# Which experts' weights stand outside the ring in the odd layer of a mixture-of-experts backbone

## The chip, the cores and the metric

The kernel runs on one core of one Trainium2 chip, in one launch. The metric is the device time of that launch in microseconds (us), lower is better. TensorE's matmuls are called PE here, its weight loads PEld, VectorE DVE, ScalarE ACT, GpSimd POOL and SyncE SP.

## What is computed

Two trunk layers run over 256 latent tokens and 256 context tokens of width 1024, in float32. Each layer is a mixer (attention and convolution) and then a hierarchical mixture of experts. The change lies in the mixture of experts of the second, odd layer, which works on the 256 latent tokens alone:

```python
def hierarchical_moe(t, wg, bg, we, be, w1, w3, w2):
    ...
    top_p, top_i = lax.top_k(jax.nn.softmax(e_logit, axis=-1), TOP_K)
    ...
    def add_expert(acc, p):
        w1_e, w3_e, w2_e, c_e = p
        hidden = jax.nn.silu(t @ w1_e) * (t @ w3_e)
        return acc + c_e[:, None] * (hidden @ w2_e), None
```

There are 32 experts in 4 groups. A token picks one group and two experts in it. Each expert has three matrices, w1 and w3 (1024 x 256) and w2 (256 x 1024), of 1 MiB each, so a layer reads 96 MiB of expert weights.

## The kernel before

**The order of the work.** The program for each engine is written out by hand, with semaphores between the engines. After the mixer, the router sorts the tokens by expert; POOL then gathers up to 64 rows of an expert at a time from DRAM, and scatters the results back to DRAM. PE goes through the experts 0 to 31 in order. The unit is `step` (line 1263), here called the step of expert e:

1. T: the gathered rows of expert e + 1 are turned (L1171);
2. Hd: the hidden values of expert e - 1 are turned (L1213);
3. U(e): the up products with w1 and w3 of expert e (`up`, L1203);
4. `more` (line 1235): if expert e has more than 64 rows, the whole chain of gathering, turning, up, hidden and down is run once more for each further block of 64. In the odd layer only expert 9 has such an extra block. Its rows are fetched by POOL (L2779), and PE waits through the chain, since nothing else of its program may overtake;
5. the down product with w2 of expert e - 1 (`down`, L1229).

**Where the weights stand.** There is a ring of 12 places in SBUF, each of 1 MiB, one weight each (`RING`, line 44). All weights that the kernel streams go through it, in order. SP issues the loads, two of 512 KiB for each place (`in_ring`, line 746, with the transfers at L744). Before it fills a place again, it waits until PE has given back the weight that stood in it (`slot_given_back`, line 689): load n waits for the release of load n - 12. PE gives back w1 and w3 of expert e with the first matmul of the down product that ends step e, and w2 of expert e - 1 with the first turn of the next step (`used`, line 1260; `freed`). In the ring, the weights stand in the order of use, which is w1 and w3 of e, then w2 of e - 1 (`order_of_use`, line 305).

Eight further weights of each layer stand in spare places (`SPARE`, line 291): SBUF that holds something else in the mixer and is free by the time of the experts. A spare place is filled once for the layer, in the mixer's last part or during routing, and takes no part in the ring. So 88 of the odd layer's 96 weights go through the ring. `SPARE[l]` maps (expert, matrix) to the number of the place: 0 and 1 are halves of `RAB`, 2 is `G`, 3 is `BIASF`, 4 is `mod_rows`, 5 is `RM`, 6 is the context's half of `X`, and `PIECES` is a place put together from eight small ones.

**SP's order in the odd layer** (`experts`, line 731): ring loads 0 to 11 and the spare loads are issued in turn while the mixer runs, each spare load as soon as the wait in front of it lets it. The last of them, place 5 and the second part of the pieces, follow the routing (`routed`). Then SP goes on with ring load 12 and all others, limited by the releases alone. After the last ring load it loads the final norm's row, waits for POOL's scatters of the first 30 experts, and loads their results back (`pairs_back`).

**Loops.** The 32 experts are 8 groups of `PER_LOOP` = 4. PE and SP write out the first `PEELED` groups one by one, since an expert with a spare place needs its own addresses; the groups from there to the seventh are a hardware loop (`Fori`), and the last group is written out again. A spare place can so only be used by an expert of a written-out group. ACT, DVE and POOL loop over groups 1 to 6 in any case. `ring_place` (line 319) gives the place of a weight within its group for the loop.

The last two experts' results are added by PE directly (`late_results`, L1327 and L1332), DVE adds the others as they come back (L2420) and the final norm follows.

Of the kernel before, what the change touches and what calls it, by code (L numbers as in the profile page):

```python
# [45 lines left out]
PER_LOOP = 4  # L46
# [236 lines left out]
def summed_slots(at):  # L283
# [5 lines left out]

PIECES = 7  # L290
SPARE = {0: {(1, 2): 3, (2, 2): 0, (4, 2): 4, (5, 2): 1, (7, 2): 2, (8, 2): 5, (10, 0): PIECES},
         1: {(1, 2): 6, (3, 2): 4, (4, 2): 0, (6, 2): 1, (7, 2): 3, (9, 2): 2, (10, 0): PIECES, (11, 0): 5}}
PIECES_FILLED = {0: 16 * 4, 1: 16 * 6}
MOE_SLOTS = [3 * EXPERTS - len(SPARE[l]) for l in (0, 1)]
LAST_GROUP = EXPERTS // PER_LOOP - 1
PEELED = 3

LATE = (EXPERTS - 2, EXPERTS - 1)
LATE_TILES = (1, 0)
# [18 lines left out]

def ring_place(l, i, q, k):

    g = i if isinstance(i, int) else PEELED
    return IN_RING[l].index((PER_LOOP * g + q, k)) - RING * g


# [4 lines left out]
def trunk(nc, A):  # L329
# [5 lines left out]
    with ctx:  # L335
# [276 lines left out]
        def extra_counts(eng, l, i):  # L612

            word = eng.value_load(extra_i[0:1, l, i:i + 1] if isinstance(i, int) else
                                  extra_i[0:1, l, bass.ds(i, 1)], min_val=0, max_val=4095)
            return [(word >> (3 * q)) & 7 for q in range(PER_LOOP)]
# [68 lines left out]
        def _(sp):  # L685
# [45 lines left out]
            def experts(l):  # L731
# [14 lines left out]
                def in_ring(i, q, k):  # L746
                    s = base + ring_place(l, i, q, k)
                    if isinstance(i, int):
                        slot_given_back(i * RING + s)
                    else:  # L750
                        sp.wait_ge(ring_free, i * RING + (s - RING + 1 - sum(k < base for k in by_vector)))
                    weight(ring[:, s % RING, :], landed[s % RING], i, q, k)
# [73 lines left out]
                else:  # L826
                    in_pieces((pieces[1][3], 0, 3, 1), (PR[:, 1, :], 1, 0, 2), (wr, 1, 2, 2))
                for e, k in ahead:
                    if e < PER_LOOP * PEELED and (e, k) != (PER_LOOP * PEELED - 1, 2):
                        in_ring(e // PER_LOOP, e % PER_LOOP, k)  # L830
                with sp.Fori(PEELED, LAST_GROUP) as i:
                    for q in range(PER_LOOP):
                        in_ring(i, q, 0)
                        in_ring(i, q, 1)
                        in_ring(i, q - 1, 2)
# [55 lines left out]
            for b in range(4):  # L891
                columns(A["even_w_out"][0], b, rows="tiles")
            experts(0)
            for i, (_, _, b) in enumerate(ODD_BLOCKS):
                if i == 2:
# [6 lines left out]
            for b in range(4):  # L902
                columns(A["odd_w_out"][0], b, rows="tiles")
            experts(1)
            sp.wait_ge(stored, 64)


        @block.tensor
        def _(pe):
# [246 lines left out]
            def experts(l):  # L1156
# [19 lines left out]
                def weight(i, q, k, wait=True):  # L1176
                    if isinstance(i, int) and (PER_LOOP * i + q, k) in SPARE[l]:
                        n = SPARE[l][PER_LOOP * i + q, k]
                        if wait:
                            pe.wait_ge(spare_landed[n], spare_filled(l, n))  # L1180
                        return pieces[l] if n == PIECES else spare[n]
                    s = base + ring_place(l, i, q, k)
                    if wait:
                        pe.wait_ge(landed[s % RING], (i + (s // RING + 1)) * 32)
                    return ring[:, s % RING, :]
# [77 lines left out]
                def step(i, q, count):  # L1263

                    T(*job_after(i, q, 1))
                    Hd(i, q - 1)
                    U(i, q)
                    if isinstance(i, int) and (i, q) == (LAST_GROUP, 1):
                        pe.wait_ge(late_ready, l + 1)
                    more(i, q, count)  # L1270
                    used(i, q, (0, 1))
                    Dn(i, q - 1)
                    used(i, q - 1, (2,))
# [74 lines left out]
                used(0, 0, (0, 1))  # L1348
                for q in range(1, PER_LOOP):
                    step(0, q, c[q])  # L1350
                for i in range(1, PEELED):
                    c = extra_counts(pe, l, i)
                    for q in range(PER_LOOP):
                        step(i, q, c[q])
                with pe.Fori(PEELED, LAST_GROUP) as i:
                    c = extra_counts(pe, l, i)
                    for q in range(PER_LOOP):
                        step(i, q, c[q])
# [41 lines left out]
            for c in range(NCH):  # L1400
                g = c % 4
# [136 lines left out]
            slot_rows(0, 0)  # L1538
            slot_rows(0, 1)
            experts(0)  # L1540


# [123 lines left out]
            first_turned(1)  # L1666
            slot_rows(1, 1)
            experts(1)


# [1223 lines left out]
```

## Time and profile before

| | us |
|---|---|
| median of 3 runs | 1025.36 |
| lowest and highest | 1023.94, 1026.17 |
| the profiled execution, whole | 1025.34 |
| its span, first to last instruction | 1023.4 |

All times of the rows below are counted from the start of this span. The odd layer's experts begin on PE at 778.32 us, with U(0). In the profile a line number is that of `kernel.py`; `ring<-in_moe_w` is a load of an expert's weight into the ring; "idle before" and the name behind an arrow tell how long an engine stood still before a row and who ended that. The slices of the page are fortieths of the span, 25.6 us each.

### The profile page before, as it was taken

Reading aid. Unit: us, or ns where it says so; the run is one execution under the profiler, and the core shown is the slowest. Engines: PE = TensorE matmul, PEld = TensorE weight load, DVE = VectorE, ACT = ScalarE, POOL = GpSimd, SP = SyncE. Lnnn points to the kernel's source line nnn. Section 1 sums busy time; section 2 is a strip of 40 time slices with the busy share of each in tenths; the row PEclk is TensorE's granted clock in tenths of the full one; section 3 lists DMA queues with packets and bytes.
Section 4 is the critical chain, followed back from the end, with each engine's and each line's share of the span. In section 5 each row is a group of like instructions: output and inputs, shape, how many; then the busy total and the mean of one; then the engine's idle time right before and its main releaser. Section 6 shows DMA issues by size and latency. Waiting matters only on the chain.

```text
span 1023.4 us, 17388 instructions
## 1 busy us (share of the span) xinstructions
PE 948.2 (93%) x5919; PEld 599.5 (59%) x5920; DVE 401.5 (39%) x884; ACT 248.8 (24%) x538; POOL 211.6 (21%) x306
## 2 busy tenths in 40 slices
PE   5999999978998899997989899999988999998896
PEld 4444458545887455555555474877875554555553
DVE  3149495553846211110011379565344212222124
ACT  4220002444334222221222240032133111111112
POOL 1007500110001343332331100000003333333310
PEclk9999999998999999999999999999999999999999
DMA  9985555896507899999999999984558997999996
GB/s 356 321 259 180 164 174 208 274 321 223 202 34 259 292 399 406 405 406 406 408 405 407 344 362 394 290 315 118 192 183 294 401 399 283 396 405 403 404 406 244
DMA packets 129944, 315.80 MB, mean 309 GB/s; under 512 B 28988, under 2 KB 60756, under 8 KB 129861
## 3 DMA queue, kind: packets, MB, share of 16 engines
q1 hardware_dynamic: 114064, 295.87, 77.9%
q0 software_dynamic: 10800, 12.72, 3.6%
q10 hardware_dynamic: 4996, 6.09, 1.7%
q8 instruction: 54, 0.88, 0.3%
q14 instruction: 30, 0.24, 0.1%
HBM read 315.00 MB, written 22.31 MB: 330 GB/s over the span
## 4 chain that ended last, share of the span: by engine, by line
PE 76%; DMA 10%; DVE 5%; issue 3%; ACT 3%; SPq 2%; ACTq 0%; POOL 0%; POOLq 0%; DVEq 0%
PE ps L1203 19%; PE ps L1003 16%; DMA ring<-in_moe_w 10%; PE ps L1229 9%; PE ps L1055 8%; PE ps L1013 5%; PE ps L1171 3%; PE ps L946 2%; SPq L744 2%; PE ps L1213 2%; PE ps L1380 1%; PE ps L991 1%; PE ps L1474 1%; PE ps L1431 1%; PE ps L1562 1%
## 5 line engine op out<-in xcount | busy, mean ns | idle before, releaser
L1203 PE MATMUL ps<-ring,RT 128*64 128x256 f32 x2096 | 255.8, 393 | 23.4 <-DMA ring<-in_moe_w 19.4
L1203 PEld LDWEIGHTS ps<-ring,RT 128*64 128x64 f32 x2096 | 159.7, 141 | 92.3 <-issue 21.1
L1003 PE MATMUL ps<-RT,ring 128*128 128x512 f32 (+1 forms) x544 | 182.1, 493 | 1.1 <-DVE RT L2454 1.1
L1003 PEld LDWEIGHTS ps<-RT,ring 128*128 128x128 f32 x544 | 102.2, 190 | 77.2 <-issue 70.6
L2331 DVE TENSOR_TENSOR RT<-RT,ps 64x256 f32<-64x256 f32 x64 | 27.1, 423 | 269.4 <-ACT RT L1808 269.4
L1229 PE MATMUL ps<-ring,RT 128*64 128x512 f32 x424 | 100.4, 593 | 2.1 <-DVE RT L2337 1.7
L1808 ACT ACTIVATE RT<-ps 64x256 f32<-64x256 f32 x64 | 24.1, 377 | 253.5 <-PE ps L1203 253.5
L2496 DVE SCALAR_TENSOR_TENSOR RAB<-RM,chan,RAB 128x512 f32<-128x512 f32 x120 | 79.7, 741 | 0.0
L2751 POOL DMA_INDIRECT pair_out<-RH,sidx_all x62 | 62.8, 1013 | 55.4 <-POOL sidx_all L2748 52.7
L2727 POOL DMA_INDIRECT RH<-hrow,idx x7 | 7.7, 1103 | 299.8 <-DMA hrow<-RH 298.3
L2739 POOL DMA_INDIRECT RH<-hrow,sidx_all x56 | 59.2, 1057 | 49.4 <-POOL sidx_all L2736 49.4
L1171 PEld LDWEIGHTS ps<-const,RH 128*128 128x128 f32 x252 | 35.0, 209 | 48.0 <-issue 46.2
L1013 PE MATMUL ps<-ring,RT 128*128 128x256 f32 x256 | 56.0, 380 | 0.0
L1802 ACT ACTIVATE RT<-ps 128x512 f32<-128x512 f32 x64 | 38.2, 597 | 72.2 <-PE ps L1171 69.7
L1229 PEld LDWEIGHTS ps<-ring,RT 128*64 128x64 f32 x424 | 31.3, 137 | 40.0 <-issue 31.3
L1013 PEld LDWEIGHTS ps<-ring,RT 128*128 128x128 f32 x256 | 48.5, 190 | 8.1 <-issue 1.6
L1171 PE MATMUL ps<-const,RH 128*128 128x128 f32 x252 | 46.3, 308 | 1.8 <-DVE idx L2301 1.8
L2337 DVE COPY RT<-ps 128x128 f32<-128x128 f32 x64 | 18.6, 291 | 74.1 <-PE ps L1213 74.1
L1055 PE MATMUL ps<-ring,RT 128*128 128x256 f32 x192 | 43.1, 381 | 0.9 <-ACT RT L1676 0.9
L2865 POOL TENSOR_TENSOR RM<-RM,PR 128x512 f32<-128x512 f32 x4 | 28.4, 7115 | 74.6 <-ACT PR L1676 74.6
L2748 POOL COPY sidx_all<-idx 128x1 int32 (+1 forms) x62 | 11.4, 184 | 153.8 <-DVE RH L2361 71.1
L1055 PEld LDWEIGHTS ps<-ring,RT 128*128 128x128 f32 x192 | 36.0, 190 | 6.8 <-ACT RT L1676 1.2
(311 smaller groups left out, 1042.3 us busy)
## 6 DMA issues: line engine op xcount, KB each, us to landing
ring<-in_moe_w SPq DMA_DIRECT2D x354, 512.0 KB, 12.9
ring<-in_w_mod SPq DMA_DIRECT2D x96, 512.0 KB, 9.5
ring<-in_odd_w_in SPq DMA_DIRECT2D x24, 512.0 KB, 9.5
ring<-in_even_w_in SPq DMA_DIRECT2D x20, 512.0 KB, 9.0
ring<-in_even_w_out SPq DMA_DIRECT2D x8, 512.0 KB, 8.3
RAB<-in_moe_w SPq DMA_DIRECT2D x8, 512.0 KB, 6.6
RAB<-pair_out SPq DMA_DIRECT2D x8, 512.0 KB, 7.8
ring<-in_odd_w_out SPq DMA_DIRECT2D x8, 512.0 KB, 7.8
```

The costliest lines, as they stand in the source:

```text
L1003: mm = pe.matmul(bank, w[:, c, P * ft:P * (ft + 1)], moving[:, c, :], start=(c == 0), stop=(c == NCH - 1))
L1013: mm = pe.matmul(bank[:, BLK * i:BLK * (i + 1)], chunk_of(c, t), w[:, c, :], start=(c == 0), stop=(c == NCH - 1))
L1055: mm = pe.matmul(bank[:, BLK * (b % 2):BLK * (b % 2 + 1)], source[:, c % 4, P * t:P * (t + 1)], w[b][:, c, :], start=(c == 0 and b % 2 == ...
L1171: mm = pe.transpose(ps[:, b, P * j:P * (j + 1)], XG[:, q % 4, j:512:4], ident)
L1203: mm = pe.matmul(bank[CAP * k:CAP * (k + 1), 0:BLK], xt(c), rows_at(w[k], c), start=(c == 0), stop=(c == NCH - 1))
L1229: mm = pe.matmul(bank[CAP * k:CAP * (k + 1), :], ht(f), w[:, D * f + 512 * k:D * f + 512 * (k + 1)], start=(f == 0), stop=(f == 1))
L1802: act.activation(XT[:, b, :, :, :].rearrange("p j a s -> p (j a s)"), ps[:, bank, :], ACT.Copy).then_inc(xT_ready, 1)
L2331: dve.tensor_tensor(HID[:, b, :], SA[:, b, :], ps[CAP:P, 2 + b, 0:BLK], ALU.mult).then_inc(hid_ready, 1)
L2496: return dve.scalar_tensor_tensor(out=out, in0=z, scalar=chan[:, ct, k:k + 1], in1=out, op0=ALU.mult, op1=ALU.add)
L2739: pool.indirect_dma_start(out=XG[:, q % 4, :], out_offset=None, in_=hrow[l], in_offset=bass.IndirectOffsetOnAxis(ap=GIDX[q % 4], axis=0), ...
L2751: pool.indirect_dma_start(out=pair_out[l], out_offset=bass.IndirectOffsetOnAxis(ap=SIDX[b], axis=0), in_=YS[:, b, :], in_offset=None, boun ...
L2865: pool.tensor_tensor(z, z, SG[:, ct % 2, :].rearrange("p (s t) -> p s t", s=2), ALU.mult).then_inc(gated_in, 1)
```

## The change

In the odd layer, the eight spare places are given to other weights. Before, they held w2 of experts 1, 3, 4, 6, 7 and 9 and w1 of 10 and 11. Now each of experts 8 to 15 has one: w2 of 8, 9, 10, 11, 13 and 14 and w1 of 12 and 15. Which weight goes into which place follows the order in which SP fills the places; when each is filled is unchanged. Since experts 12 to 15 now need their own addresses, the odd layer writes out four groups in place of three, on PE and on SP. The even layer keeps its places and its three groups.

```diff
 SPARE = {0: {(1, 2): 3, (2, 2): 0, (4, 2): 4, (5, 2): 1, (7, 2): 2, (8, 2): 5, (10, 0): PIECES},
-         1: {(1, 2): 6, (3, 2): 4, (4, 2): 0, (6, 2): 1, (7, 2): 3, (9, 2): 2, (10, 0): PIECES, (11, 0): 5}}
+         1: {(8, 2): 6, (9, 2): 4, (10, 2): 0, (11, 2): 1, (12, 0): PIECES, (13, 2): 3, (14, 2): 2, (15, 0): 5}}
...
-PEELED = 3
+PEELED = {0: 3, 1: 4}
...
-    g = i if isinstance(i, int) else PEELED
+    g = i if isinstance(i, int) else PEELED[l]
     return IN_RING[l].index((PER_LOOP * g + q, k)) - RING * g
...
                 for e, k in ahead:
-                    if e < PER_LOOP * PEELED and (e, k) != (PER_LOOP * PEELED - 1, 2):
+                    if e < PER_LOOP * PEELED[l] and (e, k) != (PER_LOOP * PEELED[l] - 1, 2):
                         in_ring(e // PER_LOOP, e % PER_LOOP, k)
-                with sp.Fori(PEELED, LAST_GROUP) as i:
+                with sp.Fori(PEELED[l], LAST_GROUP) as i:
...
-                for i in range(1, PEELED):
+                for i in range(1, PEELED[l]):
                     c = extra_counts(pe, l, i)
                     for q in range(PER_LOOP):
                         step(i, q, c[q])
-                with pe.Fori(PEELED, LAST_GROUP) as i:
+                with pe.Fori(PEELED[l], LAST_GROUP) as i:
```

Counted from 0, the ring loads of the changed layer are, for w1, w2 and w3 of an expert e written e.1, e.2 and e.3: load 12 is 4.3, then 3.2, 5.1, 5.3, 4.2, 6.1, 6.3, 5.2, 7.1, 7.3, 6.2; 23 and 24 are 8.1 and 8.3, 25 is 7.2, 26 and 27 are 9.1 and 9.3, then come 10.1, 10.3, 11.1, 11.3; 32 is 12.3, then 13.1, 13.3, 12.2, 14.1, 14.3, 15.3; 39 and 40 are 16.1 and 16.3, 41 is 15.2. From load 39 on, up to the last, load 87, both kernels have the same list; load 76 is 28.3 and load 85 is 31.3.

## Rows read from the trace of the kernel before

**Rows 1.** The page, the span in 40 slices: the DMA engines' busy tenths.

```profile
DMA  9985555896507899999999999984558997999996
```

**Rows 2.** PE's waits, 770 to 1024 us: us in total, times, longest.

```profile
PE ps L1203 <- DMA ring<-in_moe_w: 9.0, 8, 1.7
...
PEld ps L1203 <- DMA ring<-in_moe_w: 3.1, 2, 1.7
```

**Rows 3.** PE's order of time: U(7), U(8), U(9), first matmul of U(10), U(16), U(21).

```profile
823.39 3.67 PE L1203 MATMUL ps<-ring,RT 128*64 128x256 f32 x32
...
829.76 3.67 PE L1203 MATMUL ps<-ring,RT 128*64 128x256 f32 x32
...
836.14 3.67 PE L1203 MATMUL ps<-ring,RT 128*64 128x256 f32 x32
...
851.79 0.43 PE L1203 MATMUL ps<-csilu,RT 128*64 128x256 f32 x1
...
890.07 3.67 PE L1203 MATMUL ps<-ring,RT 128*64 128x256 f32 x32
...
921.97 3.67 PE L1203 MATMUL ps<-ring,RT 128*64 128x256 f32 x32
```

**Rows 4.** PE's order of time, later: U(22), U(25), U(28), U(31).

```profile
929.32 3.67 PE L1203 MATMUL ps<-ring,RT 128*64 128x256 f32 x32 [0.90 <-DMA ring<-in_moe_w]
...
953.36 5.36 PE L1203 MATMUL ps<-ring,RT 128*64 128x256 f32 x32 [1.69 <-DMA ring<-in_moe_w]
...
977.12 5.36 PE L1203 MATMUL ps<-ring,RT 128*64 128x256 f32 x32 [1.63 <-DMA ring<-in_moe_w]
...
1001.07 3.67 PE L1203 MATMUL ps<-ring,RT 128*64 128x256 f32 x32 [0.33 <-DMA ring<-in_moe_w]
```

**Rows 5.** Stretches: length, busy times, granted clock, DMA share, GB/s.

```profile
784.00:840.00 56.00, 55.81 (x409) 32.36 (x408) 11.96 (x26) 9.23 (x20) 22.72 (x37) 1.00 1.03 395
840.00:850.00 10.00, 7.69 (x52) 4.14 (x54) 1.83 (x4) 1.21 (x3) 0.00 (x0) 1.00 0.51 197
850.00:860.00 10.00, 10.00 (x74) 5.78 (x72) 2.39 (x5) 1.57 (x3) 5.76 (x9) 1.00 0.89 317
860.00:880.00 20.00, 20.00 (x150) 11.54 (x148) 4.22 (x9) 2.92 (x6) 7.66 (x14) 1.00 1.02 381
880.00:927.00 47.00, 47.00 (x340) 26.57 (x336) 10.26 (x22) 7.20 (x15) 18.18 (x29) 1.00 1.03 406
927.00:1001.00 74.00, 63.70 (x426) 38.79 (x424) 14.96 (x35) 9.25 (x19) 19.38 (x32) 0.95 1.03 404
```

**Rows 6.** SP: its wait between 836 and 852, and the loads issued behind it.

```profile
SPq L744 <- PE ps L1229: 13.7, 1, 13.7
...
850.13 3.14 SPq L744 DMA_DIRECT2D ring<-in_moe_w  x6
```

**Rows 7.** Loads (L744) issued at 784.5 to 784.9, 830 to 840, 840 to 852, 900 to 910.

```profile
DMA to landing us min/median/max: 5.1/5.6/6.2
...
DMA to landing us min/median/max: 7.8/9.8/12.2
...
DMA to landing us min/median/max: 3.7/5.5/8.0
...
DMA to landing us min/median/max: 15.1/15.6/17.1
```

**Rows 8.** The stretch around U(25), columns as in rows 5.

```profile
950.00:960.00 10.00, 8.31 (x50) 5.20 (x46) 1.41 (x3) 0.97 (x2) 2.46 (x4) 0.83 1.03 406
```

**Rows 9.** Gathers: expert 9's extra one (L2779); those issued from 880 to 920 (L2739).

```profile
DMA to landing us min/median/max: 6.4/6.4/6.4
...
DMA to landing us min/median/max: 5.8/5.9/6.6
```

**Rows 10.** Order of time at the end: SP's loads of the results, DVE's first use.

```profile
1003.19 1.75 SPq L854 DMA_DIRECT2D RAB<-pair_out  x4
...
1010.04 1.53 DVE L2420 SCALAR_TENSOR_TENSOR X<-RAB,small,X 128x512 f32<-128x512 f32 x2
```

## The prediction

> **What bounds the kernel now.** I read the page first, then the odd layer's expert stage, where the change acts. The page's DMA slices read 9 tenths from slice 30 on, with one 7 among them: nearly full, too coarse to say whether DMA or PE sets the end, but not without a hole [rows 1]. The list of who waited for whom, from 770 us on, does: PE stood 9.0 us in 8 waits (and its weight loads 3.1 us in 2) for weights in the ring [rows 2]. All of it lies late. PE's order of time shows the up products U(e) of consecutive experts starting 6.38 us apart, but for one at expert 9, up to U(21) at 921.97; the first wait for a weight is before U(22), and from there to U(31) at 1001.07 most steps are as long as the DMA makes them [rows 3, 4]. So from 922 on the weights are late, and the end is the arrival of the last ones plus a tail of 22.3 us that no load enters (1023.4 less 1001.07).
>
> When the DMA sets the end, what counts is where it stood still before. The table by stretches shows it: about 400 GB/s from 784 to 840 and 404 to 406 after 880, but 197 from 840 to 850, 317 from 850 to 860 and 381 from 860 to 880 [rows 5]. Against 405 GB/s that is 2.08 + 0.88 + 0.48 = 3.44 MB not moved, or **8.5 us** of a saturated DMA. The reason stands in SP's rows: before the load issued at 850.13 it waited 13.7 us for the product that gives a place back [rows 6]. The ring was full. Experts 1 to 11 take eight weights from spare places, so they give back few ring places, and then expert 9 runs its extra block: U(9) starts at 836.14 and U(10) at 851.79, 15.65 us instead of 6.38 [rows 3].
>
> **The change part by part.** *Places.* All 88 ring loads and 8 spare loads remain, with the same bytes and issue points; only which weight each holds changes. Experts 0 to 7 now use the ring alone and give back 3 places per step, experts 8 to 15 give back 2.
>
> First the DMA's pace. The first refill, load 12, is issued at 784.5 and its second half lands 6.2 us after its issue at 784.9, at 791.1 [rows 7]. Load 85, the second of expert 31, releases U(31) at 1001.07, after a last wait of 0.33 us for the DMA [rows 4]. That is 73 loads in 210.0 us; less the 8.5 standing still, **2.76 us a load**.
>
> *Does PE starve early?* The early experts lose their head start. U(8) needs load 24: 791.1 + 12 x 2.76 = 824.2 against 829.76, and U(9) load 27: 832.5 against 836.14 [rows 3]; earlier experts have more, since three loads take 8.28 us and a step 6.38, so that the slack shrinks by 1.9 from one expert to the next. The least slack is 3.6 us, so I cost it at nothing. Cover gone, a wait there would lengthen no load queue: the DMA keeps moving, and PE has time to lose: 12.4 us now (the 9.0, and twice the 1.7 by which a U behind a wait, at a granted clock of 0.83 over its stretch, lasts 5.36 and not 3.67 us [rows 4, 8]), and still 5.4 after a gain of 7. So the bounds of this edit at the end are 0 and what a wait early exceeds 5.4 by.
>
> *Does the ring still fill?* At 829.76 loads 0 to 26 have landed (27 of them), and 23 places are released (16 of w1 and w3, 7 of w2): 4 wait in the ring, 8 are empty. For the kernel before, the same count gives 19 released, so 4 empty and two more at 833: 6 x 2.76 = 16.6 us of loads, done by 846, and then the standstill that the table shows. From there to U(16), at 890.07 [rows 3], 60.3 us let the DMA deliver 21.8 loads; experts 7 to 15 release 16 places in this time, so there is room for 8 + 16 = 24. The pause at expert 9 is bridged. The ring gets nearly full once, just before step 16 gives back two places at about 893.7: 50.1 landed, 39 released, 0.9 place left. There the DMA may run dry: a load put on an empty queue lands 3.7 us after its issue [rows 7], of which 1.4 is half a load's own moving, so 2.3 us a spell. Bounds: 0 (the ledger holds) and 4.6 (two spells). I take 1.5, between no spell and one, since even the lowest point leaves most of a place. From expert 16 on, 3 places come back every 6.38 us, 2.13 each against 2.76, and the ring can't fill again.
>
> Here a rule of the Trainium skill speaks against the change, since it makes lone loads dear: "DMA: Bandwidth & Descriptors", section "Anatomy of one DMA", gives a transfer (issued from gpsimd there, from SP here) about 2.0 us besides its bytes at 436 GB/s. By an estimate from that page, 512 KB alone land in 3.2 us, a dry spell costs 2.0, and the sum would be 0.2 better than mine; the trace has 3.7 on an empty queue, and the measurement decides.
>
> *Peeling.* Experts 12 to 15 leave the hardware loop on PE and SP. A peeled step takes 6.37 us (U(7) to U(8)) and a looped one (921.97 - 890.07) / 5 = 6.38 [rows 3], so 0, with bounds of a few hundredths of a us on either side for the four steps. ACT, DVE and POOL keep their programs; no queue is passed by a moved load.
>
> *Gathers.* Expert 9's extra gather is on PE's path and landed 6.4 us after its issue, while loads took 9.8 [rows 7, 9]; SP's queue will be deeper then. From 880 to 920 gathers landed in 5.9 us, where loads took up to 15.6 [rows 7, 9]: no dependence on depth, so 0; were it in proportion, 6.4 x 15.6 / 9.8 = 10.2, 3.8 us of the 5.4 that PE has spare.
>
> *What is late next.* Results come back through a scatter and SP's loads at 1003.19, and DVE takes them at 1010.04 [rows 10]. They hang on the down product of expert 29 and so on load 76 of U(28), which comes forward with the rest; nothing to add.
>
> **Sum.** 8.5 recovered less 1.5 = **7.0 us**. The profiled execution took 1025.34 (span 1023.4 and 1.9 around it), the median 1025.36, the same within 0.02: 1025.4 - 7.0 = **1018.4 us**.
>
> **Rivals.** *The ring fills in the new two-place stretch* and gives back most. For: 0.9 place left by my ledger, and each step there lets the DMA move 6.38 / 2.76 = 2.3 loads into 2 places. Against: 8 empty places at expert 8. Price: new idle of 4 to 8.5, so 1021 to 1025.4; it takes the loads to run 1 to 2.5 places ahead of my count.
>
> *Slower.* The same place, decided at expert 8: were the ring full when it starts, room would be 16 for 21.8 loads, 5.8 x 2.76 = 16 us idle instead of 8.5, the end 7.5 us later, 1033. Below 5.8 - 8.5 / 2.76 = 2.7 empty places the change loses. Against: loads would have to be 5 places, 15 us, earlier than 400 GB/s [rows 5] lets them.
>
> *A larger gain with PE as the bound.* If all DMA waits go, 12.4 us, 1013. The DMA can give only 8.5, so it needs faster loads too: unlikely.
>
> The rows show what a wait costs PE beyond itself: behind the waits of 1.69 and 1.63 us U took 5.36 us, and the granted clock of the first of these stretches was 0.83, so for part of it at the lower level of 1.2 GHz [rows 4, 8]. The Trainium skill, "TensorE: Matmul & The Clock Gate", section "Part 1: The HAM clock gate", has activity release a throttle that is on by default, so by it every wait that goes gives back the slow U too and this rival's 1013 would be the forecast if PE set the end; the trace agrees on the clock, but has the weights set the end.
>
> *No effect.* The time recovered goes to another wait, such as the returned results, taken right behind SP's loads [rows 10]. They come earlier unless the scatter doesn't; 1023.3 to 1027.4.
>
> **How the numbers follow.** A run of this kernel tells a difference from none at about 0.2%, 2 us. Forecast (new idle 0 to 4) 0.70, with 1016.5 to 1021 as its own range; ring fills 0.15, of which two thirds are still faster than 1023.3; no effect 0.06; slower 0.05; larger gain 0.04. Faster: 0.70 + 0.10 + 0.04 = 0.84. Same: 0.05 + 0.06 = 0.11. Slower: 0.05. The range runs from 1015.5 (all 8.5 us, and 1 us more in the first refills) to 1023.5; it leaves out no effect, slower, larger gain and the upper third of the ring's filling, 0.20 together.
>
> **What would show it.** Right: 840 to 860 at about 400 GB/s; SP with no wait of 13.7 us there; U(0) to U(10) at the same times as now; PE's first DMA wait four to six experts later than U(22) and the waits shorter in total; U(31) at about 994. Wrong: PE waiting for the ring before U(10); a stretch below 350 GB/s between 870 and 900; DMA full throughout, and the end unmoved.

## The result, and the profile after

| | us |
|---|---|
| median of 5 runs, changed kernel | 1018.10 (1017.16 to 1018.90) |
| median of 5 runs, kernel before | 1025.36 (1023.94 to 1026.17) |
| ratio, 95% interval | 0.9933 (0.9919 to 0.9948) |
| span of the profiled execution | 1016.3 (before 1023.4) |

The changed kernel is 7.3 us faster by the medians, 7.1 by the spans. The interval of the ratio allows 5.3 to 8.3.

First the stretches of the odd layer's expert stage in the changed kernel, which answer to [rows 5]. Columns as there: length, busy times of PE, PEld, DVE, ACT and POOL, the granted clock, the DMA share, GB/s.

```profile
784.00:840.00 56.00, 56.00 (x408) 32.56 (x406) 11.96 (x26) 9.37 (x19) 22.39 (x37) 1.00 1.02 386
840.00:850.00 10.00, 7.51 (x58) 4.19 (x56) 1.14 (x3) 1.35 (x3) 0.54 (x1) 1.00 1.03 403
850.00:860.00 10.00, 10.00 (x68) 5.35 (x66) 3.05 (x6) 1.57 (x3) 4.89 (x8) 1.00 1.03 410
860.00:880.00 20.00, 20.00 (x150) 11.54 (x148) 4.25 (x10) 2.92 (x6) 7.50 (x13) 1.00 1.03 405
880.00:927.00 47.00, 47.00 (x348) 27.14 (x346) 9.83 (x21) 6.83 (x14) 18.54 (x31) 1.00 1.03 402
927.00:994.00 67.00, 61.81 (x436) 36.34 (x433) 15.39 (x36) 9.64 (x20) 20.04 (x33) 1.00 1.03 404
```

The hole is gone. Where the kernel before moved 197, 317 and 381 GB/s, the changed one moves 403, 410 and 405, through the same pause of PE (the 7.51 us of PE in the second line). Nothing like the hole has come up elsewhere; the lowest line is now the first, 386 against 395 before.

The waits of PE, as in [rows 2], and the longest wait of SP for a release between 836 and 880 us, which answers to the 13.7 of [rows 6] (us in total, times, longest):

```profile
PE ps L1203 <- DMA ring<-in_moe_w: 3.8, 5, 1.5
...
PEld ps L1203 <- DMA ring<-in_moe_w: 0.7, 1, 0.7
...
SPq L744 <- PE ps L1229: 22.7, 5, 5.4
```

SP still waits for releases, but in waits of at most 5.4 us, and the DMA engines have loads queued through them. PE's waits for weights fell from 9.0 us in 8 to 3.8 in 5, and those of its weight loads from 3.1 in 2 to 0.7 in 1.

PE's order of time: U(0), U(1), U(8) and U(9), then every U that waits for a weight: U(27), U(28), U(29), U(30), U(31). They answer to [rows 3, 4].

```profile
778.53 6.60 PE L1203 MATMUL ps<-ring,RT 128*64 128x256 f32 x32 [1.13 <-DVE idx L2301]
...
786.60 3.67 PE L1203 MATMUL ps<-ring,RT 128*64 128x256 f32 x32
...
831.22 3.67 PE L1203 MATMUL ps<-ring,RT 128*64 128x256 f32 x32
...
837.59 3.67 PE L1203 MATMUL ps<-ring,RT 128*64 128x256 f32 x32
...
962.39 3.67 PE L1203 MATMUL ps<-ring,RT 128*64 128x256 f32 x32 [0.61 <-DMA ring<-in_moe_w]
...
970.35 3.67 PE L1203 MATMUL ps<-ring,RT 128*64 128x256 f32 x32 [1.52 <-DMA ring<-in_moe_w]
...
978.07 3.67 PE L1203 MATMUL ps<-ring,RT 128*64 128x256 f32 x32 [0.88 <-DMA ring<-in_moe_w]
...
988.50 3.81 PE L1203 MATMUL ps<-ring,RT 128*64 128x256 f32 x32 [0.59 <-DMA ring<-in_moe_w]
...
993.94 3.67 PE L1203 MATMUL ps<-ring,RT 128*64 128x256 f32 x32 [0.20 <-DMA ring<-in_moe_w]
```

The first late weight is that of U(27), five experts later than U(22), and U(31) starts at 993.94, 7.13 us earlier than before: that is the gain, and the tail behind it is as long as it was (1016.3 less 993.94 is 22.4). The first two lines show what did not go to plan: U(0) took 6.60 us in place of 5.36, so that everything up to U(9) runs 1.45 us later. SP's first refill moved with it:

```profile
785.96 8.58 SPq L744 DMA_DIRECT2D ring<-in_moe_w  x10
```

Before, it was issued at 784.51. From the first refill to U(31) the loads now take 993.94 - 785.96 = 207.98 us, before 1001.07 - 784.51 = 216.56: **8.58 us less**. Of this 1.45 is lost ahead of the loads, and 7.13 arrives at the end.

### The profile page after: what moved, and what is told of

Its sections match the earlier page's. It is cut to its first block, busy times and chain, and to the rows that moved or that the text cites. A ratio compares the mean times of both kernels' runs of the same rounds, so it can differ in the third digit from the quotient of the medians.

```text
span 1016.3 us, 17328 instructions
## 1 busy us (share of the span) xinstructions
PE 949.2 (93%) x5919; PEld 598.3 (59%) x5920; DVE 401.4 (40%) x884; ACT 248.8 (24%) x538; POOL 212.3 (21%) x306
## 4 chain that ended last, share of the span: by engine, by line
PE 77%; DMA 10%; DVE 5%; issue 3%; ACT 3%; SPq 1%; ACTq 0%; POOL 0%; POOLq 0%; DVEq 0%
PE ps L1203 19%; PE ps L1003 16%; PE ps L1229 9%; PE ps L1055 8%; DMA ring<-in_moe_w 8%; PE ps L1013 5%; PE ps L1171 3%; PE ps L946 2%; PE ps L1213 2%; PE ps L1380 1%; SPq L744 1%; PE ps L991 1%; PE ps L1431 1%; PE ps L1562 1%; PE ps L1458 1%
## 5 line engine op out<-in xcount | busy, mean ns | idle before, releaser
L1203 PE MATMUL ps<-ring,RT 128*64 128x256 f32 x2096 | 256.4, 394 | 16.1 <-DMA ring<-in_moe_w 12.2
L2739 POOL DMA_INDIRECT RH<-hrow,sidx_all x56 | 59.2, 1057 | 49.4 <-POOL sidx_all L2736 49.4
## 6 DMA issues: line engine op xcount, KB each, us to landing
ring<-in_moe_w SPq DMA_DIRECT2D x354, 512.0 KB, 12.9
```

Of the source, the lines that this page charges most:

```text
L1203: mm = pe.matmul(bank[CAP * k:CAP * (k + 1), 0:BLK], xt(c), rows_at(w[k], c), start=(c == 0), stop=(c == NCH - 1))
L2739: pool.indirect_dma_start(out=XG[:, q % 4, :], out_offset=None, in_=hrow[l], in_offset=bass.IndirectOffsetOnAxis(ap=GIDX[q % 4], axis=0), ...
```

## The experiments

The theory is the prediction's: the weights' arrival sets the end, the DMA stood still while the full ring waited for PE's pause at expert 9, and the places bridge that pause if they come behind it and not ahead of it. Its rivals: that writing out the fourth group is what helps; that it helps to spread the places one to an expert, wherever they are; that late places help by themselves, pause or not; that the gain is PE's. Every ratio is that of a kernel's time to the time of the kernel before, run beside it on the same chip; "by the ratio" turns its distance from 1, or from another ratio, into us.

### Four groups written out, places as before

```diff
-PEELED = 3
+PEELED = {0: 3, 1: 4}
```

This is the changed kernel with the old table of places.

> Four groups are written out, the spare places stay as before. Standstill theory (the loads set the end, and the change wins by the DMA no longer standing still around expert 9's extra block): nothing changes, 1025.4 within 1.5 us, 840 to 850 at about 197 GB/s again, SP waiting 13.7 us for a place. Rival, that the written-out code is part of the gain: 1021 to 1023.

Measured: 1026.78 us (1024.51 to 1028.14) against 1025.89 for the kernel before on the same chip, ratio 1.0010 (0.9998 to 1.0022). The stretches of this kernel, columns as above:

```profile
840.00:850.00 10.00, 8.28 (x54) 4.14 (x54) 1.79 (x4) 0.64 (x2) 0.62 (x1) 1.00 0.47 172
850.00:860.00 10.00, 10.00 (x80) 6.12 (x80) 2.01 (x5) 1.57 (x3) 5.49 (x11) 1.00 0.99 364
860.00:880.00 20.00, 20.00 (x148) 11.39 (x146) 4.22 (x9) 3.25 (x7) 8.21 (x13) 1.00 1.01 382
```

The hole is there as before, and SP's longest wait is 14.0 us. Writing out the group has no part in the gain; the table of places has all of it.

### The places at experts 0 to 7, one each

```diff
-         1: {(1, 2): 6, (3, 2): 4, (4, 2): 0, (6, 2): 1, (7, 2): 3, (9, 2): 2, (10, 0): PIECES, (11, 0): 5}}
+         1: {(0, 2): 6, (1, 2): 4, (2, 2): 0, (3, 2): 1, (4, 2): 3, (5, 2): 2, (6, 0): PIECES, (7, 0): 5}}
```

The change made the other way round: one place to an expert too, but ahead of the pause.

> One spare weight for each of experts 0 to 7 (w2 of 0 to 5, w1 of 6 and 7), three groups written out. Standstill theory: 2 places come back per step of 6.38 us from the start, while the DMA could fill 2.3, so the ring is full before expert 8 and the DMA stands about 0.9 us in each of some five steps more than before; from expert 8 on 3 per step, but the pause at expert 9 again finds a full ring. End 4 to 6 us later than before, 1029 to 1031, and no 400 GB/s from 800 to 830. Rival, that an even spread of one per expert is what helps, wherever it lies: about 1018.

Measured: 1031.58 us (1030.61 to 1034.53), ratio 1.0064 (1.0044 to 1.0085): 6.6 us slower than the kernel before by the ratio. Its stretches:

```profile
800.00:830.00 30.00, 30.00 (x218) 16.91 (x215) 6.10 (x14) 4.27 (x9) 11.82 (x19) 1.00 0.92 329
830.00:840.00 10.00, 10.00 (x78) 6.18 (x79) 2.34 (x5) 1.57 (x3) 4.91 (x9) 1.00 0.93 326
840.00:850.00 10.00, 7.91 (x58) 4.23 (x56) 1.43 (x4) 1.35 (x3) 0.11 (x1) 1.00 0.64 252
850.00:860.00 10.00, 10.00 (x72) 5.63 (x70) 2.79 (x6) 1.57 (x3) 5.19 (x9) 1.00 0.82 292
```

Against 405 GB/s these lines lack 30 x 76, 10 x 79, 10 x 153 and 10 x 113 in units of us times GB/s, 5730 together, or 14.1 us of a saturated DMA, 5.6 more than the 8.5 of the kernel before. The DMA falls short from 800 on, since an expert gives back two places in the time of 2.3 loads. The first late weight comes already before U(18), at 904.50, and PE's waits grow to 12.9 us. It is the place in the order that counts, not one place to an expert.

### Both kernels without the pause

```diff
-                step(dve.scalar_tensor_tensor(out=over, in0=count[0:1, :].unsqueeze(2).broadcast_to(every), scalar=1.0 / CAP,
+                step(dve.scalar_tensor_tensor(out=over, in0=count[0:1, :].unsqueeze(2).broadcast_to(every), scalar=(1.0 / CAP, 0.0)[l],
...
-                    for e in LATE:
+                    for e, b in [(e, 0) for e in LATE] + [(9, 1)] * l:
```

The odd layer counts no extra blocks, so that expert 9 is a step like the others and its rows beyond 64 are left out; the second edit zeroes the rows that would be read back from its second block, with the count in two waits raised to match. It was made in both kernels.

The kernel before, so cut:

> The kernel before without expert 9's extra block in the odd layer (its rows beyond 64 are left out; their results are set to zero by one more scatter). PE has 9.3 us less to do. Standstill theory: without the pause the ring is hardly ever full, of the 8.5 us standstill 0 to 2 are left, and the end comes 6.5 to 9 us earlier, 1016.5 to 1019, with PE waiting for weights as long as now or longer (9 to 13 us). Rival, that PE's own time sets the end: 9.3 earlier, 1016, with the same waits; this run alone doesn't part them, the next one does.

The changed kernel, so cut:

> The same cut in the changed kernel. Standstill theory: there is no standstill left to recover, so 9.3 us less of PE's work moves the end by 0 to 1 us, 1017 to 1018.5, and PE's waits for weights grow from 3.8 by about 9 to 12 or 13 us; it is then as fast as the kernel before with the same cut, within 1.5 us. Rival, that PE sets the end now: 1009 to 1011, waits as before. Rival, that the late places help by themselves: 7 us faster than the kernel before with the same cut.

Measured: the kernel before 1017.27 us (1015.15 to 1017.73), ratio 0.9914 (0.9898 to 0.9931); the changed one 1018.94 (1018.11 to 1022.26), ratio 0.9932 (0.9916 to 0.9949). The old places, with the pause gone:

```profile
840.00:860.00 20.00, 20.00 (x144) 11.26 (x142) 4.64 (x10) 3.10 (x7) 7.66 (x13) 1.00 1.03 405
860.00:880.00 20.00, 20.00 (x144) 11.30 (x141) 4.33 (x10) 2.93 (x6) 7.36 (x12) 1.00 1.03 405
```

Two things follow. Without the pause the old places have no hole, and the time is 8.8 us lower (0.0086 x 1025.89), which is the 8.5 us of the standstill within the interval of 7.1 to 10.5. And the changed kernel gains nothing from the same cut: 0.9932 against 0.9933 with the pause, though PE is spared about 9.3 us of work (the 15.65 us from U(9) to U(10) [rows 3] against a step of 6.38). PE spends what it is spared in waiting, 11.9 us in 9 waits where the changed kernel had 3.8 in 5:

```profile
PE ps L1203 <- DMA ring<-in_moe_w: 11.9, 9, 1.8
```

So late places do not help by themselves, and in the changed kernel the weights alone set the end.

### 2 MiB more for the DMA, in both kernels

```diff
+                if l == 1:
+                    next_in_ring(1)
+                    for n in range(4):
+                        sp.dma_start(scratch[n], A["moe_w1"][1, 0, 512 * (n % 2):512 * (n % 2 + 1), :]
+                                     .rearrange("(p j) n -> p (j n)", j=4)).then_inc(added, 16)
```

Four copies of 512 KiB from DRAM to DRAM behind load 12, ahead of the pause. If the kernel before has idle DMA time, it takes them into it; the changed one has to pay.

In the kernel before:

> The kernel before, with four more transfers of 512 KiB on SP's queue behind ring load 12 (a piece of w1 copied from DRAM to DRAM; nothing reads it): 2 MiB more for the DMA, as much as two ring loads, some 5.5 us if a byte costs what it costs there. Standstill theory: they are paid out of the standstill around expert 9, so 0 to 1.5 us later, 1025.4 to 1027, with 840 to 850 well above 197 GB/s. Rival, that the loads are late from the start and each byte counts: 5.5 us later, 1031.

In the changed kernel:

> The same 2 MiB in the changed kernel. Standstill theory: there is no standstill to pay from (0.3 us by the table), so all of it comes on top: 5 to 6 us later than the changed kernel, 1023 to 1024.5, and PE waits for weights before U(27). Rival, that PE sets the end in the changed kernel: no change, 1018.1, since PE still waits 3.8 us that could take it up in part.

Measured: the kernel before 1026.59 us (1024.04 to 1029.46) against 1025.71, ratio 1.0009 (0.9994 to 1.0025); the changed one 1025.47 (1023.11 to 1027.39), ratio 0.9997 (0.9984 to 1.0010). The kernel before with the copies:

```profile
840.00:850.00 10.00, 7.50 (x62) 4.57 (x60) 1.14 (x3) 1.35 (x3) 1.03 (x1) 1.00 1.03 402
850.00:860.00 10.00, 10.00 (x65) 4.89 (x62) 2.35 (x5) 0.98 (x2) 4.16 (x7) 1.00 0.93 342
860.00:880.00 20.00, 20.00 (x146) 11.63 (x146) 4.72 (x11) 3.37 (x7) 8.04 (x14) 1.00 1.02 386
```

Only (30 + 630 + 380) / 405 = 2.6 us of standstill are left of 8.5, so the copies were paid out of it with 5.9, and the end stayed. In the changed kernel the same copies cost the whole gain: from 0.9933 to 0.9997 is 6.6 us, with an error of about 2, so not to be told from the 5.9. That kernel's order of PE also shows where the slack of the early experts lies; these are U(8) and U(9):

```profile
834.62 3.67 PE L1211 MATMUL ps<-ring,RT 128*64 128x256 f32 x32 [1.19 <-DMA ring<-in_moe_w]
...
843.06 3.67 PE L1211 MATMUL ps<-ring,RT 128*64 128x256 f32 x32 [1.99 <-DMA ring<-in_moe_w]
```

Put some 6 us late, the weights of experts 8 and 9 are the first that PE misses, the two that the prediction named as the tightest.

### The places four experts later

```diff
-         1: {(1, 2): 6, (3, 2): 4, (4, 2): 0, (6, 2): 1, (7, 2): 3, (9, 2): 2, (10, 0): PIECES, (11, 0): 5}}
+         1: {(12, 2): 6, (13, 2): 4, (14, 2): 0, (15, 2): 1, (16, 0): PIECES, (17, 2): 3, (18, 2): 2, (19, 0): 5}}
...
-PEELED = 3
+PEELED = {0: 3, 1: 5}
```

> One spare weight for each of experts 12 to 19, five groups written out. By my ledger the ring is 12 less 4.6 places empty at expert 12, after the pause, and releases 16 more where the DMA moves 18.5: never full, so the 0.3 us of idling that the changed kernel has left goes too and nothing more: 1017 to 1018.5, the same as the changed kernel, with the slack of U(9) unchanged and that of U(10) to U(12) 7 us or more. Rival, that the places have to lie next to the pause at expert 9 to bridge it: 1024 to 1026. Rival, that PE starves between U(9) and U(12) for want of the spares: waits there, 1019 to 1022.

Measured: 1019.36 us (1016.41 to 1022.32), ratio 0.9942 (0.9919 to 0.9964). Nothing tells it from the changed kernel (0.9933, 0.9919 to 0.9948). Its DMA moves 407, 406 and 404 GB/s from 840 to 860, to 880 and to 927, PE waits for no weight before 953.08, and SP's waits for the down products between 830 and 900 us shrink to 5.3 us in total, where the changed kernel has 35.0. So SP is seldom held up by a full ring here; and that this buys no time says that the changed kernel lost next to nothing at its lowest point.

### U(0) at the full clock

```diff
+            for _ in range(3):
+                pe.matmul(ps[:, first_bank, 0:BLK].rearrange("p (r n) -> p r n", r=2), ident,
+                          ident.unsqueeze(1).broadcast_to([P, 2, P]), start=True, stop=True)
```

Three idle products ahead of U(0), against the 6.60 us that it took in the changed kernel.

> The changed kernel with three idle products of 256 columns on PE between the routing's last matmul and U(0), where PE stands 1.1 us. In the changed kernel's profile U(0) took 6.60 us at the low clock, against 5.36 before, and the first refill was issued at 785.96 against 784.51. If the idle products raise the clock, U(0) takes 3.7 to 5.4 us and the refills start 1 to 2.5 us earlier. Standstill theory: the end follows the start of the refills, but for the pieces that the DMA still has to bring in until about 786, so 0.5 to 1.5 us earlier, 1016.5 to 1017.5. Rival, that this early time is slack: 1018.1. If the clock doesn't rise, nothing is learnt.

Measured: 1018.76 us (1016.50 to 1021.02), ratio 0.9938 (0.9918 to 0.9958). In the profile U(0) took 3.67 us and the first refill was issued at 782.47, 3.5 earlier than in the changed kernel's, but the medians show no gain, as the rival had it that this early time is slack. The run settles little: the profiled execution was the fastest of its six (1016.50), and U(0) took 3.67 us also in the profiles of four kernels of this study that do not touch what is ahead of it (the first, the second, the one with the places four experts later, and the changed kernel with the longer pause below), so it isn't known how often the unaltered kernel has a long one.

### A longer pause, in three kernels

```diff
+                            for _ in range(12 * l):
+                                pe.matmul(bank[:, 0:BLK].rearrange("p (r n) -> p r n", r=2), ident,
+                                          ident.unsqueeze(1).broadcast_to([P, 2, P]), start=True, stop=True)
```

Twelve idle products at the head of expert 9's extra block in the odd layer. They took 5.4 us on PE, but a part of that fell into time in which PE stood still anyway: from U(9) to the U of its extra block it is 10.20 us with them and 5.51 without, so the pause is 4.7 us longer. The first line is that of the changed kernel without them, where U(9) started at 837.59, the other two are that kernel's with them:

```profile
843.10 3.67 PE L1203 MATMUL ps<-ring,RT 128*64 128x256 f32 x32 [0.69 <-ACT RT L1830]
```

```profile
834.37 3.67 PE L1203 MATMUL ps<-ring,RT 128*64 128x256 f32 x32
...
844.57 3.67 PE L1203 MATMUL ps<-ring,RT 128*64 128x256 f32 x32 [0.69 <-ACT RT L1833]
```

The changed kernel was run again beside them, with no edit.

The kernel before:

> The kernel before, with twelve idle products of 256 columns on PE at the head of the odd layer's extra block, so that the pause at expert 9 is some 5 to 6 us longer. Standstill theory: the ring is already full there, so the DMA stands still for all of it, and the end is 5 to 6 us later, 1030.5 to 1031.5. Rival, that the ends of PE's waits are what counts: PE has 12.4 us of waits later on that take it up, 1025.4.

The changed kernel:

> The same in the changed kernel. Standstill theory with my ledger: at its lowest point the ring has 0.9 place left, which is 2.5 us, so about half of the pause is bridged and the rest is a new standstill between 850 and 900: 2 to 4 us later, 1020 to 1022. If the ledger is off and there is more room: 1018. If the ring is already at its edge: 1023.5 and more.

The places at experts 12 to 19:

> The same with the spare places at experts 12 to 19. By the ledger there are 5 places of room behind the pause, 15 us, and PE has about 5 us of waits left that the pause can use up: the DMA doesn't stand still anywhere, 0 to 1.5 us later than without the longer pause, 1018 to 1020. Rival, that a longer pause costs the same wherever the places lie: 5 to 6 us more, as in the kernel before.

The changed kernel again:

> The changed kernel once more, on the chip of the three others, so that they are compared with it and not across days: 1017 to 1019.

Measured, beside 1025.57 us for the kernel before:

| kernel | us | ratio (95%) |
|---|---|---|
| before, longer pause | 1031.32 (1028.40 to 1036.21) | 1.0052 (1.0033 to 1.0070) |
| changed, longer pause | 1024.38 (1021.36 to 1026.28) | 0.9986 (0.9972 to 1.0000) |
| places at 12 to 19, longer pause | 1020.07 (1019.64 to 1021.14) | 0.9945 (0.9924 to 0.9966) |
| changed, again | 1019.07 (1017.06 to 1020.30) | 0.9928 (0.9906 to 0.9950) |

In the kernel before, the longer pause goes straight into the standstill:

```profile
840.00:850.00 10.00, 9.31 (x62) 7.18 (x60) 0.42 (x1) 0.97 (x2) 0.66 (x1) 1.00 0.70 274
850.00:860.00 10.00, 8.59 (x58) 4.37 (x56) 2.39 (x5) 0.97 (x2) 2.13 (x3) 1.00 0.26 77
```

SP's waits for releases in that kernel, 836 to 870 us:

```profile
SPq L744 <- PE ps L1229: 29.2, 4, 17.5
```

The pause costs 5.3 us by the ratio, and SP's longest wait grows from 13.7 to 17.5. In the changed kernel it opens the hole that the rival of the filling ring named, behind the pause and up to the places that expert 16 gives back:

```profile
860.00:880.00 20.00, 20.00 (x145) 11.67 (x144) 4.85 (x10) 2.99 (x7) 8.29 (x13) 1.00 0.98 380
880.00:900.00 20.00, 20.00 (x146) 11.57 (x148) 4.57 (x11) 3.46 (x7) 7.52 (x13) 1.00 0.99 372
900.00:927.00 27.00, 27.00 (x200) 15.55 (x198) 5.62 (x12) 3.90 (x8) 10.79 (x17) 1.00 1.01 383
```

Against 405 GB/s this is (500 + 660 + 594) / 405 = 4.3 us of standstill. The run was a **miss** in its size: 2 to 4 us were expected, and it cost 5.9 by the ratios (0.9986 less 0.9928, with an error of about 2.7) and 5.3 by the medians. So most of the longer pause came through, if not all of it, and the room behind the pause was smaller than the ledger had it. With the places at 12 to 19 the same stretches have no hole:

```profile
860.00:880.00 20.00, 20.00 (x150) 11.53 (x148) 4.22 (x9) 2.92 (x6) 8.87 (x15) 1.00 1.03 405
880.00:927.00 47.00, 46.93 (x330) 26.13 (x327) 10.26 (x22) 7.20 (x15) 17.84 (x29) 1.00 1.03 404
```

and the pause costs 0.3 us by the ratios (0.9945 less 0.9942), 0.7 by the medians, both inside the error. In this kernel PE and its weight loads wait for no weight at all from 770 us on: here PE sets its own pace.

Beside that miss, four runs lie above their expected ranges: the places at 0 to 7 by 0.6 us, the changed kernel without the pause by 0.4 and with the copies by 1.0, and the places at 12 to 19 by 0.9 (two more by less than 0.1). Each went the way that the theory said.

### A better version?

None of the kernels beats the changed one beyond the error: places at 12 to 19 have 0.9942 and the warm start 0.9938, against 0.9933 and 0.9928 in two series. Places at 12 to 19 are as fast and stand a longer pause. With a router that sends more rows to some expert, that would be the version to take; for this input there is nothing between them.

## Why the prediction was right, point by point

**What bounds the kernel** was read rightly. The DMA's standstill sets the price: taking it away by removing the pause brings 8.8 us, adding 2 MiB ahead of it costs the kernel before nothing that can be told from zero, and costs the changed kernel 6.6. Three figures beside it are off and bear on nothing in the sum: the page's digit for slice 30 is 8, counted from 0, and the 9s begin at 31; the low end of the range is 1025.4 - 8.5 - 1 = 1015.9 by its own terms and not 1015.5; and by the ledger 4 to 8.5 us of new idle need the loads 2.3 to 4 places ahead of the count (0.9 and 2.76 us for each further one), where the rival said 1 to 2.5.

**8.5 us recovered** held. The three stretches of [rows 5] run at 403, 410 and 405 GB/s, and the loads between the first refill and U(31) take 8.58 us less.

**New idle, 1.5** was too much, and it is the first of two terms that were mis-sized. From 880 to 927 the changed kernel moves 402 GB/s where the one before moved 406: 4 x 47 / 405 = 0.46 us. In steps of four microseconds the place can be seen:

```profile
888.00:892.00 4.00, 4.00 (x26) 2.08 (x24) 1.19 (x3) 0.97 (x2) 1.24 (x2) 1.00 1.03 407
892.00:896.00 4.00, 4.00 (x36) 2.40 (x34) 0.55 (x2) 0.38 (x1) 2.02 (x3) 1.00 1.03 409
896.00:900.00 4.00, 4.00 (x32) 2.35 (x30) 1.07 (x3) 0.60 (x1) 1.43 (x3) 1.00 0.98 377
900.00:904.00 4.00, 4.00 (x29) 1.99 (x25) 0.98 (x2) 0.38 (x1) 1.26 (x2) 1.00 1.03 412
```

It is one dip, of 4 x 28 / 405 = 0.3 us, at 896 to 900, where the ledger had its lowest point at about 893.7 (the kernel runs 1.45 us later there). The count of places found the spot. What it did not have right is the margin of 0.9 place: of a pause 4.7 us longer about half should have been bridged. In the profiled execution of that kernel the standstill from 860 to 927 is 4.3 us where the changed kernel has 0.3, so 4.0 of the 4.7 came through. An earlier start does not explain it. The first refill was issued at 781.92 there, 4 us before the changed kernel's, but PE was early too (U(9) at 834.37 and not 837.59), and from 774 up to U(9) the DMA had moved less: 365 x 60.37 = 22.0 MB, in the changed kernel 355 x 63.59 = 22.6. The changed kernel first, then the one with the longer pause:

```profile
774.00:837.59 63.59, 61.39 (x458) 35.59 (x453) 15.57 (x43) 10.23 (x21) 25.89 (x41) 0.95 0.95 355
```

```profile
774.00:834.37 60.37, 58.13 (x447) 34.11 (x447) 14.99 (x41) 9.65 (x20) 25.88 (x41) 1.00 0.97 365
```

So the ring was about half a place emptier, and not fuller, when the pause came. What fits is a cost that the prediction itself had and the ledger of that run left out: 0.9 place is 2.5 us of loads, and a load put on an empty queue needs 2.3 us besides its own moving, so that next to nothing of the margin is left, as the dip of 0.3 us says too. By this estimate 4.7 us, less the 1.3 of the half place, come on top of the 0.3, which is 3.7 against the 4.3 read. No run tried it apart.

The Trainium skill, "DMA: Bandwidth & Descriptors", section "Anatomy of one DMA", whose fixed cost was weighed against the 3.7 us of [rows 7], got no test here: a dry spell of one lone load does not show in the changed kernel, and the dip of 0.3 us is shorter than either price.

**U(0) to U(10) at the same times as now** failed in the profiled execution, and there it is the second mis-sized term, which was costed at 0. U(0) ran for 6.60 us in place of 5.36, at a granted clock of 0.68 in place of 0.83 over 774 to 784:

```profile
774.00:784.00 10.00, 7.80 (x74) 4.66 (x71) 3.90 (x18) 1.19 (x2) 5.01 (x7) 0.68 0.59 194
```

So more of that stretch was at the lower level of 1.2 GHz. The first refill came 1.45 us later, and from 784 to 840 the DMA moved 386 GB/s for 395, (9 x 56) / 405 = 1.24 us less. This is not the change's doing: PE's program ahead of U(0) is the same, and the same kernel in its second series showed 5.36 us. In the kernel before, a start this much later should have shortened the standstill, as the copies of 2 MiB did, where the changed kernel has none left to take it from; this was not tried. Nor is it known that the medians hold such a loss: the warm start had its first refill 3.5 us earlier, and its median is no lower.

**The sum**, 7.0, is so made of other parts than forecast in the two profiled executions: 8.5 recovered, less 0.5 of new idle, less 1.2 of a late start, 6.8 by the GB/s and 7.1 by the spans. One term was 1.0 too dear and the other 1.2 too cheap. The predicted 1018.4 is near the 1018.1 of the runs partly by that luck, as far as one execution can tell.

**PE does not starve early**: right. No U before U(27) waits for a weight, and with the weights some 6 us later U(8) and U(9) are the first to wait, by 1.19 and 1.99 us.

**Peeling and gathers at 0**: right. Four written-out groups alone give 1.0010. Gathers between 820 and 850 landed 6.1 to 6.4 us after their issue, as before [rows 9], though the loads of SP's queue now took 16.4 us there, for 9.8 before [rows 7]:

```profile
DMA to landing us min/median/max: 6.1/6.3/6.4
...
DMA to landing us min/median/max: 16.2/16.4/17.4
```

The first line is that of the gathers (L2739) issued from 820 to 850, the second that of the loads (L744) issued from 830 to 840.

**What is late next**: nothing, as forecast. SP's loads of the results moved with the rest, from 1003.19 [rows 10] to 995.72:

```profile
995.72 1.75 SPq L854 DMA_DIRECT2D RAB<-pair_out  x4
```

**The rivals.** *The ring fills* did not happen at this pause, but does at one 4.7 us longer. *Slower* was right as a mechanism: with the ring full ahead of the pause, as the places at 0 to 7 make it, the kernel loses 6.6 us. The rival's 7.5 was for another case, a full ring and two places a step behind it, which was not run. *No effect* fell. *PE as the bound* fell too, and the longer pause shows how far off it is: with the places at 12 to 19 and a pause 4.7 us longer, PE waits for no weight and the kernel takes 1020.07, so PE's own chain without the longer pause would end at about 1020.07 - 4.7 = 1015.4 (an estimate from these two numbers; the rival had 1013). The changed kernel of that series, 1019.07, stands 3.7 above it.

That rival counted 1.7 us more for two U behind long waits, and that price is not fixed. In the changed kernel U(28) took 3.67 us behind a wait of 1.52, with a granted clock of 1.00 over 966 to 976. In the same kernel with the longer pause U(28) took 5.36 behind a wait of the same length, and its stretch has 0.83; the U before it had waited 0.61 us in the one and 1.42 in the other. U(27) and U(28) in PE's order of time with the longer pause, and then the stretch:

```profile
965.10 3.67 PE L1203 MATMUL ps<-ring,RT 128*64 128x256 f32 x32 [1.42 <-DMA ring<-in_moe_w]
...
973.07 5.36 PE L1203 MATMUL ps<-ring,RT 128*64 128x256 f32 x32 [1.52 <-DMA ring<-in_moe_w]
```

```profile
969.00:979.00 10.00, 8.48 (x50) 5.15 (x46) 2.95 (x10) 1.17 (x3) 1.19 (x2) 0.83 1.03 401
```

The Trainium skill, "TensorE: Matmul & The Clock Gate", section "Part 1: The HAM clock gate", says that the time lost to the low clock varies from one run of a kernel to the next; the lengths of U(0), with the same program ahead of it, agree with it. The two of U(28) do not test it, since the waits ahead of them differ.

## What to carry to other kernels

Where a ring of buffers feeds an engine, keep a ledger of loads that could have landed against places given back, and look for the consumer's longest pause: the ring must be as empty as the engine can bear when the pause begins. Buffers outside the ring belong to the consumers at and behind the pause, since each of them given to an earlier one takes a place that the ring would have got back before it. Such a standstill also hides other costs, and once it is gone they show in the time: 2 MiB of other transfers cost nothing that could be told from zero with it and 6.6 us without. And the last place of such a ledger is no reserve: with 0.9 place left by the count, most of a longer pause came through.

## What the runs showed of the hardware that was not expected

U(0), 32 products of one shape at one point of the program, took between 3.67 and 6.60 us in different executions, and the granted clock of 774 to 784 went with it: 0.68 in the changed kernel's profile (6.60 us), 0.83 in that of the kernel before (5.36), 1.00 in that of the changed kernel with the longer pause (3.67). Its start moved too, and with both the first refill: 781.92 and 785.96 in two kernels that are the same up to there, of which about 1.3 is the start of U(0) (777.26 and 778.53) and the rest its length. Little of this arrived at the end: with the warm start the refills began 3.5 us earlier and the span of that execution was 1.6 shorter, and the medians show nothing.

Copies of 2 MiB from DRAM to DRAM cost 5.9 us of the standstill and 6.6 at the end, where as many bytes of loads, four of 512 KiB, take two places' worth, 2 x 2.76 = 5.5 us. With an error of about 2 us at the end, the three cannot be told apart.
